# Weights laid out by partition, and the first modulation chunks split between TensorE and VectorE

## What was changed

On the host, every weight is rearranged so that each of the 128 partitions finds all that it holds of a chunk in one stretch (16 KB for a 2 MB chunk). The small vectors are packed in the same way into three arrays: `cols` (the inputs c and c_ctx, biases and norm gains, by column, 81 KB), `lam`, and `consts`, which now also holds the head gains, the router's weight and its bias (0.9 MB). The loads of single vectors on SyncE's and ScalarE's queues go, and with them the transposes that turned them into columns. In `ada0` to `ada3` TensorE multiplies columns 0 to 383, while VectorE sums columns 384 to 511 in 16 operations of 128x128 a chunk; a product with ones adds these over the partitions. VectorE scales the first three token tiles before it adds the biases.

```diff
+FIRST_PE = 3 * P
+FIRST_CHUNKS = [(0, f"ada{n}") for n in range(4)]
+def partition_major(w):
+    lead, (rows, cols) = w.shape[:-2], w.shape[-2:]
+    w = w.reshape(lead + (rows // P, P, cols))
+    return np.ascontiguousarray(np.swapaxes(w, -3, -2)).reshape(lead + (P, rows // P * cols))
+def column_pieces(w, width):
+    return np.stack([partition_major(w[..., a:a + width]) for a in range(0, w.shape[-1], width)], axis=1)
...
         def chunk_free(eng, l, name):
             after(eng, *book.get(("chunk_done", (l, name)), ("none", 0)))
+            if (l, name) in FIRST_CHUNKS:
+                after(eng, *book.get(("chunk_summed", (l, name)), ("none", 0)))
...
             def ada_first():
...
                     for k in range(KD):
-                        last = mm(ps[0:2, :], CS[:, k::KD], w[:, k, :], start=(k == 0), stop=(k == KD - 1))
+                        last = mm(ps[0:2, 0:FIRST_PE], CS[:, k::KD], w[:, k, 0:FIRST_PE], start=(k == 0), stop=(k == KD - 1))
                     product(last, key)
                     chunk_done(0, f"ada{n}", key)
-                    if n == 0:
-                        small_rows()
+                pe.wait_ge(sem("const_loaded"), 16)
                 for n in range(4):
                     after(pe, "act_adar", n)
                     key = ("ada", 0, n)
                     ps = bank_open(pe, key)
-                    for c in range(4):
-                        last = tp(ps[:, 2 * c:2 * c + 2], AROW[n][:, c * P:(c + 1) * P], ident[0:2, 0:2])
+                    for c in range(FIRST_PE // P):
+                        tp(ps[:, 2 * c:2 * c + 2], AROW[n][:, c * P:(c + 1) * P], ident[0:2, 0:2])
+                    after(pe, "dve_acc", (0, n, KD - 1, 1))
+                    for s in range(2):
+                        last = mm(ps[:, 6 + s:7 + s], AFIRST[n][s], ones[:, 0:1], start=True, stop=True)
                     product(last, key)
...
             def small_loads():
-                sp.dma_start(CROW[0:KD, :], A["c"].rearrange("o (k p) -> (o k) p", p=P)).then_inc(sem("c_loaded"), 16)
-                sp.dma_start(CROW[KD:2 * KD, :], A["c_ctx"].rearrange("(k p) -> k p", p=P)).then_inc(sem("c_loaded"), 16)
+                sp.dma_start(COLS[:, :], A["cols"]).then_inc(sem("cols_loaded"), 16)
+
+            def row_loads():
+                sp.dma_start(LAMR, A["lam"].rearrange("p (l n) -> p l n", l=DEPTH)).then_inc(sem("lam_loaded"), 16)
                 sp.dma_start(CST[:, :], A["consts"]).then_inc(sem("const_loaded"), 16)
...
-                src, k = source(l, name)
-                width = src.shape[2]
-                dst = SLOTS[s][:, 0:k * width].rearrange("p (k n) -> p k n", k=k)
-                sp.dma_start(dst, src).then_inc(sem(f"w_loaded{s}"), 16)
+                src = source(l, name)
+                sp.dma_start(SLOTS[s][:, 0:src.shape[1]], src).then_inc(sem(f"w_loaded{s}"), 16)
...
                 def load_w(ex, j, x):
-                    k = KF if x == 2 else KD
-                    sp.dma_start(ESLOT[3 * j + x].rearrange("p (k n) -> p k n", k=k),
-                                 expert_w[x][bass.ds(ex, 1)].rearrange("o p k n -> p (o k) n")).then_inc(e(f"ew_loaded{3 * j + x}_"), 16)
+                    sp.dma_start(ESLOT[3 * j + x], expert_w[x][bass.ds(ex, 1)].rearrange("o p n -> p (o n)")).then_inc(
+                        e(f"ew_loaded{3 * j + x}_"), 16)
...
                     if (cl, name) == (0, "ada0"):
-                        vector_loads()
+                        row_loads()
...
+            def ada_sums(n):
+
+                w = chunk(dve, 0, f"ada{n}").rearrange("p (k n) -> p k n", k=KD)
+                after(dve, "dve_c", 0)
+                for k in range(KD):
+                    for s in range(2):
+                        c = CS[:, s * KD + k:s * KD + k + 1]
+                        if k == 0:
+                            ins = ts(AFIRST[n][s], w[:, k, FIRST_PE:512], c, None, ALU.mult)
+                        else:
+                            after(dve, "dve_acc", (0, n, k - 1, s))
+                            ins = stt(AFIRST[n][s], w[:, k, FIRST_PE:512], c, AFIRST[n][s], ALU.mult, ALU.add)
+                        sig(ins, "dve_acc", (0, n, k, s))
+                book["chunk_summed", (0, f"ada{n}")] = ("dve_acc", (0, n, KD - 1, 1))
...
             start()
             for l in range(DEPTH):
                 if l == 0:
-
+                    norm(0, 0, 0, TILES - 1)
+                    for n in range(4):
+                        ada_bias(0, n)
                     after(dve, "dve_mod", (0, 3))
                 modulation(l, 0)
-                norm(l, 0)
+                norm(l, 0, TILES - 1 if l == 0 else 0)
```

More of the change, by code:

```diff
@@ L99, with across, down, laid_out @@
 G_MQ, G_MK, G_DQ, G_DK, G_END = 0, 96, 192, 320, 448
+VEC_AT, CROW_END = 2 * KD, 2 * KD + DEPTH * V_END
+GAIN_AT = C_END
+RB_AT = GAIN_AT + DEPTH * G_END
+RW_AT = RB_AT + NE
+ROWS_END = RW_AT + KD * NE
+PIECES = (("ckv", 0, OFF_KD), ("kd", OFF_KD, OFF_VD), ("vd", OFF_VD, OFF_CQ), ("cq", OFF_CQ, OFF_QD), ("qd", OFF_QD, OFF_GATE),
+          ("g0", OFF_GATE, OFF_GATE + 512), ("g1", OFF_GATE + 512, OFF_GATE + 1024),
+          ("g2", OFF_GATE + 1024, OFF_GATE + 1536), ("g3", OFF_GATE + 1536, OFF_GATE + 2048))
+def partition_major(w):
[4 more added lines that the diff above has]
+    return np.stack([partition_major(w[..., a:a + width]) for a in range(0, w.shape[-1], width)], axis=1)
+def across(v):
+    return np.broadcast_to(v.reshape(1, -1), (P, v.size))
+def down(v):
+    return v.reshape(-1, P).T
+def laid_out(x):
+    f = lambda name: np.asarray(x[name], dtype=np.float32)
+    out = {"x": f("x"), "ctx": f("ctx")}
+    vec = [np.concatenate([down(f(name)[l]) for name in ("ada_b", "attn_norm_g", "ffn_norm_g", "mla_q_norm_g", "mla_kv_norm_g", "diff_sub_g")],
+                          axis=1) for l in range(DEPTH)]
+    out["cols"] = np.concatenate([down(f("c")), down(f("c_ctx"))] + vec, axis=1)
+    gain = [across(f(name)[l]) for l in range(DEPTH) for name in ("mla_q_g", "mla_k_g", "diff_q_g", "diff_k_g")]
+    out["consts"] = np.concatenate([constants()] + gain + [across(f("router_b")), partition_major(f("router_w"))], axis=1)
+    out["lam"] = np.concatenate([across(f("diff_lam")[l]) for l in range(DEPTH)], axis=1)
+    out["ada_w"] = column_pieces(f("ada_w"), 512)
+    for name, a, b in PIECES:
+        out["w_" + name] = partition_major(f("w_in")[..., a:b])
+    out["w_out"] = column_pieces(f("w_out"), 512)
+    for name in ("mla_w_uq", "mla_w_ukv", "w_o_mla", "w_o_diff", "moe_w_gate", "moe_w_up", "moe_w_down", "sh_w_gate", "sh_w_up", "sh_w_down"):
+        out[name] = partition_major(f(name))
+    return {name: np.ascontiguousarray(a) for name, a in out.items()}
 def layer_chunks(l):
@@ L162 @@
 NP = 5
-SHARED = {"pe_small": "pe_start", "pe_adar": "pe_start", "act_c": "act_start", "act_lam": "act_start", "act_adar": "act_start",
-          "dve_c": "dve_start", "dve_vec": "dve_start", "dve_lam": "dve_start",
+SHARED = {"pe_adar": "pe_start", "act_c": "act_start", "act_lam": "act_start", "act_adar": "act_start",
+          "dve_c": "dve_start", "dve_lam": "dve_start",
           "pe_logit": "pe_route", "pe_htok": "pe_route", "pe_place": "pe_route", "pe_jobs": "pe_route",
@@ L231, in build @@
         STG = sb("STG", [P, 4096])
-        CST = sb("CST", [P, C_END])
-        GAIN = sb("GAIN", [P, DEPTH, G_END])
-        VEC = sb("VEC", [P, DEPTH, V_END])
+        CST = sb("CST", [P, ROWS_END])
+        COLS = sb("COLS", [P, CROW_END])
         CS = sb("CS", [P, 2 * KD])
@@ L241, in build @@
         SUBG = sb("SUBG", [P, 1])
-        RW = sb("RW", [P, KD, NE])
-        RB = sb("RB", [P, NE])
         SSX = sb("SSX", [P, TILES])
@@ L300, in build @@
         ACC = [[STG[:, 3072 + 512 * i:3584 + 512 * i] for i in range(2)], [RTF[:, 512 * i:512 * (i + 1)] for i in range(2)]]
-        AROW = [STG[0:2, 512 * i:512 * (i + 1)] for i in range(4)]
+        AROW = [STG[0:2, 512 * i:512 * i + FIRST_PE] for i in range(4)]
+        AFIRST = [[STG[:, 2048 + 256 * n + P * i:2048 + 256 * n + P * (i + 1)] for i in range(2)] for n in range(4)]
         ZERO = HT[:, 4:6, :].rearrange("p a n -> p (a n)")
@@ L342, in first_hidden @@
             eng.wait_ge(sem("pad_stored"), 16)
-            after(eng, "dve_vec", DEPTH - 1)
             after(eng, "dve_lam", 0)
[L346 to L349, removed]
+        LAMR = HT[:, 0, :].rearrange("p (l n) -> p l n", l=DEPTH)
+        GAIN = CST[:, GAIN_AT:RB_AT].rearrange("p (l n) -> p l n", l=DEPTH)
+        RB = CST[:, RB_AT:RW_AT]
+        RW = CST[:, RW_AT:ROWS_END].rearrange("p (k n) -> p k n", k=KD)
+        CIN = COLS[:, 0:VEC_AT]
+        VEC = COLS[:, VEC_AT:CROW_END].rearrange("p (l n) -> p l n", l=DEPTH)
         PS = [ctx.enter_context(nc.psum_tensor(f"PS{i}", [P, 512], F32)) for i in range(8)]
@@ L432, in _ @@
             mm, tp = nc.tensor.matmul, nc.tensor.transpose
[L434 to L446, removed]
             def ada_first():
```

(66 more changed lines are left out.)

## The program it belongs to

```python
silu_c, silu_cc = silu(c), silu(c_ctx)
for l in range(2):
    mod   = silu_c  @ ada_w[l] + ada_b[l]            # 1024 x 6144: shift, scale, gate, twice
    mod_c = silu_cc @ ada_w[l][...] + ada_b[l][...]  # the same for the context stream
    h = rms_norm(x, attn_norm_g[l]) * (1 + scale) + shift   # tokens of both streams
    p = h @ w_in[l]                                  # 1024 x 4384 (latent)
    x = x + gate * (merge(p, mla(p), diff(p)) @ w_out[l])
    f = rms_norm(x, ffn_norm_g[l]) * (1 + scale_f) + shift_f
    y = shared_expert(f)
    for e in top2_of_best_group(sigmoid(f @ router_w)):     # 16 experts
        y += w_e * ((silu(f @ w_gate[e]) * (f @ w_up[e])) @ w_down[e])
    x = x + gate_f * y
return x[latent tokens]
```

## The kernel as it stood

| | |
|---|---|
| median of 3 runs | 1819.16 us (1817.77 to 1821.06) |
| profiled execution, its own time | 1822.11 us |
| its span, granted TensorE clock | 1820.2 us, 0.954 |
| busy: PE, DVE, ACT, POOL | 1647.7, 1029.7, 738.0, 498.3 us |
| chain that ended last: PE, DVE, DMA | 78%, 8%, 6% |
| main queue | 149100 packets, 352.53 MB |
| moved in 0 to 17 us | 239 GB/s, DMA share 0.74 |
| moved in 27 to 48 us | 393 GB/s, DMA share 1.05 |
| moved in 900 to 1000 us (experts, layer 0) | 399 GB/s, DMA share 1.04 |
| moved in 1550 to 1650 us (experts, layer 1) | 361 GB/s, DMA share 1.04 |

### Profiler output for the unedited kernel

One profiled execution on the slowest core, in us unless ns is written; L12 is line 12 of the kernel. 1 busy time (PEld: TensorE's weight loads), 2 busy tenths in 40 slices (PEclk: granted clock), 3 DMA queues, 4 the chain that ended last, 5 costly groups with the idle time before them and its releaser, 6 DMA issues.

```text
span 1820.2 us, 19656 instructions
## 1 busy us (share of the span) xinstructions
PE 1647.7 (91%) x6569; PEld 1098.2 (60%) x6569; DVE 1029.7 (57%) x1643; ACT 738.0 (41%) x1131; POOL 498.3 (27%) x463
## 2 busy tenths in 40 slices
PE   6999899889998899899999819989899889999994
PEld 1655556634444464588888715445686658888773
DVE  0677458735574332688888652236401338888783
ACT  1111155510000111588888631135300128888872
POOL 1335440000000010244444453460000104444443
PEclk9999999899999989999999959999899899999997
DMA  9534320033558027499999572121221298999992
GB/s 331 196 139 173 116 93 1 1 113 118 186 186 321 1 83 264 164 352 399 398 400 397 231 268 81 70 93 47 93 93 57 108 321 288 369 355 370 365 350 83
DMA packets 155386, 367.23 MB, mean 202 GB/s; under 512 B 6046, under 2 KB 9020, under 8 KB 155324
## 3 DMA queue, kind: packets, MB, share of 16 engines
q1 hardware_dynamic: 149100, 352.53, 53.7%
q0 software_dynamic: 3600, 13.11, 1.9%
q10 hardware_dynamic: 2624, 0.80, 0.2%
HBM read 345.97 MB, written 20.45 MB: 201 GB/s over the span
## 4 chain that ended last, share of the span: by engine, by line
PE 78%; DVE 8%; DMA 6%; POOL 3%; issue 3%; ACT 1%; SPq 1%; DVEq 0%; ACTq 0%; POOLq 0%
PE PS L519 14%; PE PS L652 13%; PE PS L787 8%; PE PS L789 8%; PE PS L788 8%; PE PS L668 5%; PE PS L726 5%; DMA W<-in_moe_w_gate 4%; PE PS L741 2%; PE PS L580 2%; PE PS L606 2%; PE PS L456 2%; PE PS L478 1%; PE PS L759 1%; DVE MX L1504 1%
## 5 line engine op out<-in xcount | busy, mean ns | idle before, releaser
L789 PE MATMUL PS<-VS_R,HT_R 128*128 128x512 f32 x768 | 302.4, 394 | 0.0
L1216 ACT ACTIVATE VS_R<-W 128x1024 fp32r<-128x1024 f32 x256 | 264.5, 1062 | 67.2 <-PE PS L789 54.7
L1709 DVE TENSOR_TENSOR W_R<-W,VS_R 128x1024 fp32r<-128x1024 f32 x192 | 241.8, 1300 | 37.8 <-ACT VS_R L1216 35.7
L1924 POOL TENSOR_TENSOR W_R<-W,VS_R 128x1024 fp32r<-128x1024 f32 x64 | 163.5, 2555 | 329.7 <-ACT VS_R L1216 329.7
L519 PE MATMUL PS<-W,HT 128*128 128x512 f32 (+1 forms) x576 | 227.7, 551 | 2.4 <-DVE HT L1400 2.4
L787 PE MATMUL PS<-VS_R,OT_R 128*128 128x512 f32 x512 | 204.7, 400 | 2.6 <-DVE W_R L1709 2.6
L788 PE MATMUL PS<-W_R,OT_R 128*128 128x512 f32 x512 | 201.0, 392 | 0.0
L519 PEld LDWEIGHTS PS<-W,HT 128*128 128x128 f32 x576 | 107.5, 190 | 105.5 <-issue 96.1
L789 PEld LDWEIGHTS PS<-VS_R,HT_R 128*128 128x128 f32 x768 | 145.7, 190 | 31.5
L652 PE MATMUL PS<-HT,W 128*128 128x512 f32 (+1 forms) x384 | 140.3, 522 | 3.2 <-issue 3.2
L787 PE MATMUL PS<-VS_R,HT_R 128*128 128x512 f32 x256 | 104.4, 408 | 10.0 <-DVE HT_R L1736 8.7
(11 more groups left out here) (242 smaller groups left out, 2770.8 us busy)
## 6 DMA issues: line engine op xcount, KB each, us to landing
W<-in_moe_w_gate SPq DMA_DIRECT2D x32, 2048.0 KB, 13.4
W<-in_moe_w_up SPq DMA_DIRECT2D x32, 2048.0 KB, 18.4
QT<-in_moe_w_down SPq DMA_DIRECT2D x16, 2048.0 KB, 12.9
KTM<-in_moe_w_down SPq DMA_DIRECT2D x16, 2048.0 KB, 12.9
W<-in_w_in SPq DMA_DIRECT2D x14, 2048.0 KB, 8.9
W<-in_ada_w SPq DMA_DIRECT2D x11, 2048.0 KB, 12.9
KTM<-in_ada_w SPq DMA_DIRECT2D x7, 2048.0 KB, 8.0
VS<-in_ada_w SPq DMA_DIRECT2D x6, 2048.0 KB, 8.3
```

Of the source, the lines that this page charges most:

```text
L789: last = mm(ps[:, :], xl[:, xs], wh[:, ws], start=False, stop=final)
L1216: fn(HIGH[p], ESLOT[3 * j + x][:, 1024 * p:1024 * (p + 1)], ACT.Copy).then_inc(e("e_high"), 1)
L1709: tt(ELOW[3 * j + x][:, cols], ESLOT[3 * j + x][:, cols], HIGH[p], ALU.subtract).then_inc(e("e_low"), 1)
L1924: gt(ELOW[3 * j + x][:, 3072:4096], ESLOT[3 * j + x][:, 3072:4096], HIGH[3], ALU.subtract).then_inc(e("e_plow"), 1)
```

## A guess before measuring

The prediction took the late first modulation chunk with TensorE's work behind it, and layer 1's waits for gate weights on a full queue, as the bounds: 1819 - 12 (start) - 7 (experts) = 1800 us, range 1788 to 1811 us.

## Timing with the edit

Change in run time: -1.0%.

The changed kernel takes 1801.27 us (median of four runs, 1800.06 to 1805.2) against 1820.11 us for the one before in the same comparison: a ratio of 0.9899, 95% interval 0.9882 to 0.9916, so 18.8 us less. A later comparison gave 1805.23 against 1821.94 us, 0.9914 (0.9897 to 0.9931). The profiled execution's span is 1798.6 us instead of 1820.2 us.

The account below looks back on a forecast made before the run.

Parts of the forecast that it names:

- 12 us at the start: Start, up to the tokens' transposes: they start near 39.5 us instead of 51.9 us, 12 us less, and the gain stays.
- 7 us in the experts: Layer 1's experts, and a few us in layer 0: gate weights arrive sooner by partition-major rows; counted as 7 us.
- thin loads: Kernel start: the first modulation chunk waits for one small load instead of some twenty, landing near 9 us, not 17.2.
- first chunk near 9 us: Kernel start: the first modulation chunk, 2.1 MB in 5.3 us at 393 GB/s, lands near 9 us instead of 17.2 us.
- fourth near 28 us: Kernel start: the last of four modulation chunks (chunk 3, counted from 0) lands near 28 us, after constants and lambda rows.
- TensorE done near 33 us: Modulation chunks at the start: three quarters of about 6.9 us, 5.2 us a chunk, below the 5.3 us of arrival.
- VectorE near 34 us: Modulation chunks at the start: 64 operations of 128x128, together 19 us from about 15 us on, end near 34 us.
- transposes at 39.5 us: Tokens' transposes start near 39.5 us, after biases and the last tile, with three tiles scaled ahead; before, 51.9 us.
- about 13 us are to be had: Late layer 1 experts, 1665.7 to 1796.3 us: some 6.5 experts take 130.5 us instead of 117.
- the doubt that the layout moves bytes faster: Expert weights: whether 128 pieces of 16 KB move faster than 1024 of 2 KB; given 6 in 10.
- the 17.5 us pieces on the chain: Late layer 1 experts: 17.5 us and 17.6 us on the chain, taken as waits for gate weights from a full queue.
- The rival (long pieces 3% slower, 1825 us): Both expert phases: long pieces cost some 9 us each and eat the start's 12 us; chance of slower 0.03.

## Afterwards

### Why the prediction was right, and which step was not

The forecast was 1800 us, as 12 us at the start and 7 us in the experts. The kernel took 1801.27 us.

- **Main cause, the start.** The projections begin at 46.08 us instead of 58.46 us, 12.4 us sooner (47.16 us in a second trace of the changed kernel). By the chains of these traces, 7.1 us come from the first chunk's earlier landing (10.11 instead of 17.23 us), 3.6 us from the shorter work on the four chunks, 2.0 us from having three token tiles scaled before the biases, and 0.3 us are lost behind the transposes' start. Three runs bear on these parts. With the small vectors packed but every weight in rows, the first product starts at 11.17 us: so the landing does not need the layout of the weights, and the other traces with the changed start lie between 10.1 and 11.1 us. With all columns on TensorE the projections begin 1.4 to 2.45 us later than in the two traces of the changed kernel; with the biases ahead of the scaling, 1.3 to 2.4 us later; with all weights in rows, 1.2 to 2.3 us later.
- **What "thin loads" stands for.** Two things changed at once: the thin loads became one packed load, and the first chunk is now issued ahead of the constants, at 1.18 us instead of 1.94 us. At 393 GB/s the 0.80 MB of ScalarE's queue and the 0.37 MB of constants that went ahead of the chunk or beside it would take 3.0 us (an estimate from these figures); with the 0.8 us of the earlier issue that is 3.8 of the 6 us. What cost the rest, and how order, number and bytes share it, no run separates.
- **The forecast of the steps: first chunk near 9 us, fourth near 28 us, TensorE done near 33 us, VectorE near 34 us, transposes at 39.5 us.** Measured 10.1, 28.8, 34.1, 32.9 and 39.2 us. The first chunk came late and TensorE's first quarter took 7 us and not 5.2 (7.1 to 7.4 us in four traces), so TensorE ended 1.1 us later than said. VectorE was quicker: a chunk's 16 sums took 4.2 us, 17 us in all against 19. The two misses cancelled by luck, since the later of the two engines was TensorE and not VectorE; the end of the stage came out right, by the other engine.
- **The experts, right in kind.** The forecast counted 7 us for weights that arrive sooner. Layer 1's expert phase fell from 303.6 to 297.1 us, with a gate weight landing in 8.9 instead of 13.4 us and none left on the chain. With the expert layout alone the kernel of before took 1813.82 us against 1821.94, a ratio of 0.9961, and its phase 297.2 us. In all five traces with that layout the phase took 297.1 to 297.2 us, in the three with rows 303.6 to 306.2 us. The whole times of the changed kernel with the expert weights alone back in rows (a ratio of 0.9897 against 0.9899) show no loss, though, and this isn't explained.
- **The step that failed: "about 13 us are to be had" there.** The forecast took the last 130.5 us of layer 1's phase for 6.5 experts, each worth 18.0 us, and so read 117 us as the floor. The last two experts do not run at 18 us: even with no wait for weights, the stretch from the transposes of expert 15 of 16 (1733.17 us) to the last result (1774.42 us) is 41.3 us. From expert 10 to that point it took 137.5 us before and 131.4 us after. The term was 6.5 us, and a few tenths in layer 0, not 13 and more; it came out near 7 by luck, because it had been halved for the doubt that the layout moves bytes faster. That doubt was the wrong one: the layout took away every wait for a gate weight.
- **How the 17.5 us pieces on the chain had to be read.** The forecast took the two pieces of 17.5 and 17.6 us for gate weights as waits. A piece named DMA lasts from the issue to the landing, and most of it ran beside TensorE's work. The idle time it caused stands in the view of waits of layer 1's experts (engine, line, waited for: us in total, times, longest); first the kernel of before, then the changed kernel with the expert weights alone in rows:

```profile
ACT VS_R L1216 <- DMA W<-in_moe_w_gate: 5.1, 5, 1.1
```

```profile
ACT VS_R L1236 <- DMA W<-in_moe_w_gate: 6.2, 6, 1.8
```

  Five waits, 5.1 us, near the 6.5 us gained. With the layout by partition this row is gone.
- **The layout moves bytes faster.** No row of before showed it; the changed kernel with and without all its weights in rows does, with the DMA engines full in both. From 17 to 27 us it moved 387 GB/s at a share of 1.05 with rows and 433 at 1.01 without, 12% more; from 27 to 48 us 393 and 419, 7% more, where 2 KB pieces became 16 KB ones. The Trainium skill, "DMA: Bandwidth & Descriptors", section "Why small descriptors are slow (HBM only)", names a fixed overhead of about 3 cycles a packet beside one cycle for 32 bytes. An estimate by it is 67/64 for pieces of 2 KB and 515/512 for 16 KB, so 4% between them: the direction agrees, the measured size is larger. The Trainium skill, the same page, section "Where 436 GB/s comes from", puts the ceiling of the ports at 435 GB/s, which the 433 measured here agree with. It also says that reads from HBM are bound near 358 GB/s per core; the measurement, on one core running alone, lies above that.
- **The rival (long pieces 3% slower, 1825 us) did not come.** Neither expert phase grew, and the rate rose.
- **A full queue alone did not price the layout.** In the kernel of before the DMA share was 1.04 in both layers' expert phases, yet layer 0 moved 398 GB/s and waited 0.4 us for gate weights, and layer 1 moved 361 to 365 GB/s and waited 5.1 us. Why the same share moved fewer bytes in layer 1 isn't shown.
- **Left open.** Between the two expert phases the trace of before shows 446.2 us and the five with the expert layout 443.6 to 443.8 us; of the two others with rows one shows 446.1, one 441.0 us. So it isn't plainly the layout, and no run separates it. With all weights in rows layer 0's phase took 300.0 us, with rows otherwise 297.9 and 298.2 us. Which of the thin loads (those of SyncE's queue or the broadcasts of ScalarE's) delayed the first chunk wasn't tried apart. The parts of the start are single traces with scatter of about 1 us. In a later comparison the expert layout alone gave 7.1 us and the whole change 15.7 us of the kernel of before, so 8.6 us, give or take some 4, for all the rest: the 12.4 us of the start are read from traces and not confirmed by whole times.

### What to carry to other kernels

Before a change of layout, look at whether the consumer waits for the transfers, and not only at whether the queue is full: with the DMA share at 1.04 in both layers, 16 KB pieces per partition gave 6.5 us of 304 back in layer 1, where the weights were waited for, and 0.3 us in layer 0, where they hardly were. At the very start of a kernel, put the first large load ahead of all but the one small load that its consumer needs, and pack the small ones: here it landed some 6 us sooner, though order and packing were not tried apart. And price a stretch that ends in a drain (the last work, when nothing new follows) against the same stretch without the wait, not against its steady period.

### What the runs showed of the hardware that was not expected

**GpSimd waits out VectorE.** The scaling of a token tile needs a statistic that GpSimd computes on 128x1. In the kernel of before that operation took 0.19 us. In the changed kernel, GpSimd and then VectorE (start us, us):

```profile
31.33 1.63 POOL L1846 TENSOR_SCALAR RX<-SSX 128x1 f32<-128x1 f32 x1 [28.44 <-ACT QT L1058]
...
33.71 0.75 POOL L1846 TENSOR_SCALAR RX<-SSX 128x1 f32<-128x1 f32 x1
```

```profile
29.16 3.76 DVE L1355 SCALAR_TENSOR_TENSOR STG<-W,CS,STG 128x128 f32<-128x128 f32 x14
33.66 0.75 DVE L1415 TENSOR_SCALAR QT<-X,RX 128x1024 f32<-128x1024 f32 x1 [0.75 <-POOL RX L1847]
```

Each ends just as VectorE's operation (or its run of sums, at 32.92 us) ends, so scaling one tile delays the statistic of the next: tiles follow at 1.46 us, though ScalarE's squares come every 1.29 us. The 1.63 us cover some six of the sums, so GpSimd did not get in between them. With the biases ahead of the scaling, VectorE does not scale while the statistics are made, and three of four took 0.19 us again (from 34.17, 35.08 and 36.71 us). The Trainium skill, "SBUF — State Buffer", section "Terms", describes a port pair for which the two engines contend, held by one for its whole instruction while the other blocks. The trace agrees, 0.75 us beside 0.75 us.

**TensorE's clock fell before the tokens' transposes, and not only with the new tail.** From 34 to 39 us TensorE ran 29 small transposes and products with ones, busy 3.87 of 5 us. Read microsecond by microsecond, the granted clock was 1.00 up to 36 us, 0.50 of full (the 1.2 GHz level) from 37 to 43 us, and 1.00 again from 44 us on; the 32 transposes of tokens took 5.68 us. With all columns on TensorE the clock stayed at 1.00 through an idle time of 2.41 us, and they took 3.71 us. Of the 4.3 us by which the split brought the transposes forward, 1.85 us went back this way. The kernel of before had no products with ones and lost nearly the same: after 3.3 us of idle time its clock was 0.50 from 53 to 55 us, and the transposes took 5.38 us. So what separates the runs isn't shown.

**Loads in short pieces hold the queue that issues them.** At the start SyncE issues three chunk loads in a row, first of the changed kernel with all weights in rows, then of the changed kernel:

```profile
2.74 12.85 SPq L932 DMA_DIRECT2D W<-in_ada_w  x3
```

```profile
2.59 1.90 SPq L923 DMA_DIRECT2D W<-in_ada_w  x3
```

The single first load before them takes 0.42 us in both. With rows the three take 12.85 us and the tokens' loads behind them are issued from 15.63 us on; by partition they take 1.90 us, and the tokens' loads are issued from 4.54 us on.
